# Pooling's edge products moved among the down products, the meta fold taken off TensorE, and two first transposes put later, in a hybrid decoder trunk

### Which function is being tuned?

```python
for layer in range(DEPTH):                      # DEPTH = 2
    if layer % 2 == 0:
        mix = attn_recurrent_mixer(h, ...)
    else:
        mix = multiscale_pool(h, w_pool[j], pool_scale[j])
    h = layer_norm(ALPHA * h + mix, ln_mix_g[layer], ln_mix_b[layer])
    h = layer_norm(ALPHA * h + swiglu(h, w_gate[layer], w_up[layer], w_down[layer]), ...)

def multiscale_pool(h, w_pool, scale):          # windows 2, 4, 8, 16, each on 256 of the columns
    ...                                         # mean of the last w rows, minus the row itself
    d = (mean - hf[..., sl]).astype(h.dtype)
    outs.append(d @ w_pool[g])
    return jnp.concatenate(outs, axis=-1) * scale

def swiglu(h, w_gate, w_up, w_down):
    return (jax.nn.silu(h @ w_gate) * (h @ w_up)) @ w_down      # D_FF = 2816
```

### What does the change do?

The edge products become a function of their own, which TensorE runs behind the third group (`j == 2`) of the down products instead of right behind the band products. ScalarE copies its half of the pooled tile behind two weight splits (`high_w`, `high_d`) instead of ahead of them, VectorE its half behind the third addition of down products. The fold's identity products go: ScalarE copies the second partial sum to the partitions of the first, into a part of `dT` that is free then, and VectorE adds it. At the start of the trunk three tiles are transposed ahead of the first gate products; the other two between the first gate and the first up products.

```diff
+    meta_rest = dT[:, 1, :, :].rearrange("p k t -> p (k t)")
...
-    FIRST = 5
+    FIRST, FIRST_CHUNK = 5, 3
...
-                    pe.wait_ge(n0.lo, 2 * (3, FIRST)[ch])
+                    pe.wait_ge(n0.lo, 2 * (FIRST_CHUNK, FIRST)[ch])
...
                     last.then_inc(gu_psum, 1)
-
-        def down(g):
+                    if ff == 0 and ch == 0 and g == 0:
+                        for j in range(FIRST_CHUNK, FIRST):
+                            n0.turn(pe, j)
+
+        def down(g, edges=()):
...
                 last.then_inc(down_psum, 1)
+                if j == 2:
+                    for tile in edges:
+                        pool_edges(tile)
 
         def pool_d(j):
...
             for k in range(DC):
                 nc.tensor.matmul(banks[:, PB + k // 4, k % 4 * P:(k % 4 + 1) * P], y[:, m, k * P:(k + 1) * P], band[:, k // 2, :],
                                  start=(k % 4 == 0), stop=False)
+
+        def pool_edges(j):
+
+            m = j + 1
             for k in range(DC):
...
-        def fold():
-
-            pe.wait_ge(y_added, downs_to(PAIRS - 2) + 2)
-            for r in (slice(0, N_META), slice(MH, MB)):
-                if r.start:
-                    pe.wait_ge(folded, 1)
-                for half in range(2):
-                    last = nc.tensor.matmul(banks[0:N_META, PB + half, :], ident[r, r], y[r, 0, half * 512:(half + 1) * 512],
-                                            start=(r.start == 0), stop=(r.start > 0))
-                last.then_inc(folded, 1)
-
-        for j in range(FIRST):
+        for j in range(FIRST_CHUNK):
             n0.turn(pe, j)
...
             if g:
-                down(g - 1)
+                down(g - 1, [T - 4 for T, normed, pooled in steps if T - 4 in pooled])
...
-            if g == PAIRS:
-                fold()
             gate_up(2 * g + 1)
... (ScalarE)
             gated(2 * g)
-            for T, normed, pooled in steps:
-                if T - 4 in pooled:
-                    turned_d(T - 4)
             if 2 * g + 2 < NFF:
                 high_w(2 * g + 2)
             if g:
                 high_d(2 * g)
+            for T, normed, pooled in steps:
+                if T - 4 in pooled:
+                    turned_d(T - 4)
+            if g == PAIRS:
+                act.wait_ge(y_added, downs_to(PAIRS - 2) + 2)
+                nc.scalar.activation(meta_rest[0:N_META, :], y[MH:MB, 0, :], ACT.Copy).then_inc(folded, 1)
... (VectorE)
             gated(2 * g)
-            for T, normed, pooled in steps:
-                if T - 4 in pooled:
-                    turned_d(T - 4)
             if g:
                 for j in range(of_pair(g - 1)[0].NJ):
                     add(g - 1, j)
+                    for T, normed, pooled in steps:
+                        if T - 4 in pooled and j == 2:
+                            turned_d(T - 4)
...
                 if g == PAIRS:
-                    dve.wait_ge(folded, 2)
-                    for half in range(2):
-                        nc.vector.tensor_copy(y[0:N_META, 0, half * 512:(half + 1) * 512], banks[0:N_META, PB + half, :])\
-                          .then_inc(unfolded, 1)
-                    dve.wait_ge(unfolded, 2)
+                    dve.wait_ge(folded, 1)
+                    nc.vector.tensor_tensor(y[0:N_META, 0, :], y[0:N_META, 0, :], meta_rest[0:N_META, :], ALU.add)\
+                      .then_inc(unfolded, 1)
+                    dve.wait_ge(unfolded, 1)
```

### Where does the old version spend its time?

One profiled execution on the slowest core, in us unless ns is written; L12 is line 12 of the kernel. 1 busy time (PEld: TensorE's weight loads), 2 busy tenths in 40 slices (PEclk: granted clock), 3 DMA queues, 4 the chain that ended last, 5 costly groups with the idle time before them and its releaser, 6 DMA issues.

```text
span 2577.3 us, 36237 instructions
## 1 busy us (share of the span) xinstructions
PE 2487.5 (97%) x14052; PEld 2140.6 (83%) x14052; DVE 1291.0 (50%) x2494; ACT 848.5 (33%) x1416; POOL 1064.0 (41%) x622
## 2 busy tenths in 40 slices
PE   7999999889999989999999999999999999999997
PEld 7889999667888778899997888888888888888885
DVE  6799999788886423333333333333233332232224
ACT  3685222333443323322222333322333332332222
POOL 1433213454554414444443544444444444454442
PEclk9999999989999999999999999999999999999998
DMA  4101230333333233333232323333323333233331
GB/s 137 34 18 51 85 101 22 107 101 108 98 109 100 85 107 107 114 87 88 88 99 82 89 75 99 90 99 90 99 84 91 87 115 96 86 96 115 107 98 49
DMA packets 274997, 231.39 MB, mean 90 GB/s; under 512 B 10768, under 2 KB 255568, under 8 KB 274832
## 3 DMA queue, kind: packets, MB, share of 16 engines
q1 hardware_dynamic: 266640, 220.59, 28.7%
q10 hardware_dynamic: 8192, 8.52, 0.9%
HBM read 215.81 MB, written 12.71 MB: 89 GB/s over the span
## 4 chain that ended last, share of the span: by engine, by line
PE 59%; DMA 1%; POOL 1%; DVE 0%; ACT 0%; issue 0%; POOLq 0%; SPq 0%; ACTq 0%; DVEq 0%
PE banks L2018 37%; PE banks L2049 19%; PE banks L2085 1%; PE banks L2063 1%; PE banks L1716 1%; PE banks L2072 1%; DMA cq_raw<-in_w_up 0%; DMA last_draw<-in_w_down 0%; PE banks L2040 0%; PE banks L2043 0%; POOL dL L1936 0%; POOL wL L1929 0%; DVE y L2276 0%; PE banks L2096 0%; ACT dH L2148 0%
## 5 line engine op out<-in xcount | busy, mean ns | idle before, releaser
L2018 PE MATMUL banks<-hL,wH 128*128 128x512 f32 (+1 forms) x1760 | 620.6, 353 | 6.4 <-ACT hid L2157 5.2
L1929 POOL TENSOR_TENSOR wL<-cq_raw,wH 128x2048 fp32r<-128x2048 f32 x87 | 405.7, 4663 | 530.0 <-ACT wH L2142 530.0
L2018 PE MATMUL banks<-hH,wL 128*128 128x512 f32 (+1 forms) x1760 | 619.3, 352 | 0.0
L2018 PE MATMUL banks<-hH,wH 128*128 128x512 f32 (+1 forms) x1760 | 617.2, 351 | 0.0
L2250 DVE TENSOR_TENSOR hid<-hid,banks 128x512 f32<-128x512 f32 (+1 forms) x110 | 64.3, 585 | 745.4 <-PE banks L2018 645.9
L2018 PEld LDWEIGHTS banks<-hL,wH 128*128 128x128 f32 x1760 | 332.3, 189 | 56.5 <-ACT hid L2157 6.2
L2018 PEld LDWEIGHTS banks<-hH,wL 128*128 128x128 f32 x1760 | 332.1, 189 | 46.4
L2018 PEld LDWEIGHTS banks<-hH,wH 128*128 128x128 f32 x1760 | 332.8, 189 | 45.0
L1936 POOL TENSOR_TENSOR dL<-last_draw,dH 128x1024 fp32r<-128x1024 f32 x88 | 220.5, 2506 | 333.1 <-ACT dH L2148 333.0
L2276 DVE TENSOR_TENSOR y<-y,banks 128x512 f32<-128x512 f32 (+1 forms) x340 | 232.2, 686 | 196.6 <-PE banks L2049 195.7
L2049 PE MATMUL banks<-dH,hidL 128*128 128x512 f32 x704 | 280.0, 398 | 2.3 <-issue 2.3
(11 more groups left out here) (269 smaller groups left out, 4282.0 us busy)
## 6 DMA issues: line engine op xcount, KB each, us to landing
cq_raw<-in_w_gate SPq DMA_DIRECT2D x88, 512.0 KB, 4.6
cq_raw<-in_w_up SPq DMA_DIRECT2D x88, 512.0 KB, 6.0
last_draw<-in_w_down SPq DMA_DIRECT2D x88, 512.0 KB, 3.4
w_out_part<-in_w_out SPq DMA_DIRECT2D x60, 512.0 KB, 4.0
va<-in_w_in SPq DMA_DIRECT2D x10, 1024.0 KB, 5.4
va<-in_x SPq DMA_DIRECT2D x8, 512.0 KB, 4.3
vg_scratch<-y ACTq DMA_DIRECT2D x32, 128.0 KB, 1.7
y<-in_x SPq DMA_DIRECT2D x8, 512.0 KB, 7.6
```

The source lines that it names most:

```text
L1929: nc.gpsimd.tensor_tensor(wL[:, ff % 2, :, :, :].rearrange("p g k f -> p (g k f)"), raw[:, :, :, :].rearrange("p g k f -> p (g k f)"), wH[ ...
L2018: last = nc.tensor.matmul(banks[:, GU + (2 * q + g) % 3, 0:n], wt[:, ff % 2, g, k, :], h[:, k, a:a + n], start=(k == 0 and part == 0), sto ...
```

### How long did it take before?

| | |
|---|---|
| time before, median of 3 | 2568.9 us (2568.14 to 2572.41) |
| profiled execution | 2579.01 us, span of the trace 2577.3 us |
| TensorE busy | 2487.5 us, 97% of the span |
| granted TensorE clock, mean of the span | 0.987 of full speed |
| VectorE, ScalarE, GpSimd busy | 50%, 33%, 41% |
| share of gate and up products (L2018) in the chain that ended last | 37% |
| share of down products (L2049) | 19% |
| share of mixing (L2085), of band (L2063), of edge products (L2072) | 1%, 1%, 0% |

### Faster or slower?

Run time stayed within half a per cent, up by 0.35%.

The changed kernel takes 2578.7 us (median of 6 runs, 2578.36 to 2584.58), the kernel before 2572.49 us (median of 6, 2568.14 to 2576.78). The ratio is 1.0035, interval 1.0023 to 1.0047: about 9 us slower (5.9 to 12.1); the two medians differ by 6 us.

The account below looks back on a forecast made before the run. TensorE was taken to set the end throughout the trunk, so removed work and new waits show in full. 2568.9 - 7 (removals) + 11.4 (stalls) + 3 (clock falls) - 1 (start) = 2575 us, range 2566 to 2584.

Parts of the forecast that it names:

- 6 x 1.9 = 11.4 us: Six pairs in phases 1 and 2: mixing products wait for ScalarE's late copy, about 1.9 us of TensorE stall each.
- The removals and the start: TensorE's trunk: fold and two clock losses gone, together about 7 us; start of the trunk about 1 us less.
- the fall of the clock behind the fold: After the fold the clock fell to 0.57 for 4 us; about 1.7 us lost, taken as gone.
- one behind the first edge products: Behind the first tile's edge products the clock stood at 0.84 over 10 us; 1.6 us lost, taken as gone.
- The 1 us for the later transposes: Start of the trunk: later transposes delay TensorE 1 to 2 us, absorbed by the wait near 990 us; about 1 us less.
- The wait near 990 us: TensorE's 3 us wait near the trunk's start, followed by a clock of 0.51; expected to absorb the transposes' delay.
- the case that it was wrong: Stall covered, or clock gives back more, as when the 990 us wait's fall is spared: 2560 us; chance of faster 0.08.
- two falls, 3 us, on the new stalls: Some new stalls before the mixing products bring a clock fall of 1.6 us each; two put in, 3 us.
- clock terms, 3.3 us back and 3 us lost: Back: 1.7 us behind the fold, 1.6 us behind the first tile's edge products; lost: 3 us for two falls behind new stalls.

### Why was the prediction right in its direction and main term, and wrong in smaller ones?

**The main cause.** The change made the kernel 0.35% slower because ScalarE's copy of the pooled tile was put behind its split of the down weights. That split can only start when the down products end, and the mixing products, which follow the down products on TensorE at once, wait for the copy. Taken out of the changed kernel, with the copy ahead of the split again, the time went from 1.0035 to 0.998 of the kernel before. Put alone into the kernel before, it cost 0.41%. The traces show the loss in the pooling's stage: from the first band product to the last mixing product it is 573.5 to 575.1 us in the three kernels whose copy comes early, and 588.4 to 588.9 us in the three whose copy comes late. TensorE has no other work in its order there, so each of the six stalls is lost in full.

**The stall was predicted as 6 x 1.9 = 11.4 us, and that is what it cost.** The estimate added a start delay, the split's 1.06 us and the copy's 0.60 us end to end. In the trace of the changed kernel the mixing products start 2.13 us behind the start of the last down product (2.1 to 2.4 us in the six pairs), and 0.23 us where nothing stalls: a delay of 1.9 us in five pairs and 2.1 us in one, 11.5 us in all. The waits in the profile add up to 10.4 us only, because they count from the modelled end of that product, 0.4 us behind its start, where the next product could have started after 0.23 us.

The Trainium skill, "PSUM — Partial Sum Buffer", section "Engine vs sequencer instructions", says that ScalarE's queue is strictly first in, first out, and that matmuls start and complete in program order. The trace agrees: the copy's input was ready at 1487.47 us, yet the copy ran at 1495.63 us, behind a split that had waited 10.33 us, and TensorE ran nothing past the waiting mixing products.

**The removals and the start were predicted to give about 8 us, counting the fall of the clock behind the fold and one behind the first edge products.** With the fold and the start alone the kernel was 0.24% faster, about 6 us (2.8 to 9.5). In the trace of the changed kernel the fold's 3.83 us are gone, and so is the fall of the clock behind it: from the first down product to the first band product it is 436.1 us instead of 441.6. The 1 us for the later transposes is not shown. The wait near 990 us did shrink, from 3.0 to 1.8 us, but the wait ahead of the first gate products grew from 1.2 to 3.6 us; from the first transposes to the end of the wait near 990 us it is 30.3 and 31.6 us in the two traces with the old start, and 31.9 to 33.0 us in the four with the new one. The fall of the clock behind the wait near 990 us is gone too, which the prediction had kept for the case that it was wrong. The start cannot be credited with it: with only the copy moved, so with the old start and a wait of 2.7 us, it was absent as well, and in the changed kernel with the copy put back ahead it came behind a wait of 1.92 us.

**The step that failed is the clock in the pooling.** The prediction put two falls, 3 us, on the new stalls, and counted the fall behind the first tile's edge products as gone. The trace of the changed kernel does have two new falls, but neither is behind a stall: both are right behind the edge products, at 1530.0 and 1574.3 us. So the fall behind the first tile went and two came behind later ones. The edge products' place is not shown to cure or to bring them. With the copy early, the pooling's falls in the traces were one in the kernel before and none with the fold and the start alone (both with the edge products beside the band products), and none with the edge products in their new place. In the three traces with the late copy, 18 stalls were followed by one fall; their 24 tiles of edge products by five, three of these in the old place. Why they came more often with the late copy stays open. That the number of falls was guessed right was luck.

**The edge products' place is worth nothing that these runs resolve.** With the copy early, 0.998 with the new place and 0.9976 with the old one; with the copy late, 1.0035 and 1.0028. Each pair lies within its intervals. The products cost TensorE 1.95 us per tile in either place (in the page before their line has 1% of the chain that ended last, not 0%).

**Where the sum stands.** In the two traces the trunk is 3.9 us longer after the change: 8.0 us less up to the first band product, 13.6 us more from there to the last mixing product, and 1.7 us less behind it, where the trace before has one more fall of the clock (0.91 over 2540 to 2560 us, 1.00 after). Of the 13.6 us the stalls are 11.5. The runs say +6 us by the medians and +9 us (5.9 to 12.1) by the ratio, where the forecast was +6. The falls differ from run to run, but these runs show no lower clock behind the loss: the mean granted clock was 0.9882 over the six runs of the changed kernel and 0.9877 over 30 runs of the kernel before. The forecast's clock terms, 3.3 us back and 3 us lost, nearly cancelled, and so their wrong places hardly moved the sum.

The bubble is also one that repeats. The Trainium skill, "Perfetto Trace Analysis", section "Optimization Strategy", says that the same gap coming again on the engine that should be full can mean that buffers are short. Here it agrees in part: the mixing products do wait for the two banks that the copy empties, but the moved statement, with no bank added, removed all six waits.

### What carries over to other kernels?

When a copy out of PSUM is moved within an engine's order, look at what the instructions ahead of it wait for, not at how long they take: 1.6 us of ScalarE work became a stall because it had to wait for the very products that the consumer follows. Put such a copy ahead of the instruction with the late wait, in the idle time that the timeline shows in brackets (here 10.33 us). Price such a stall by how much later the next product starts (1.9 us here), not by the idle time in brackets (1.7 us). And time the parts of a bundled change one by one: here a gain of about 6 us was hidden under a loss of 10 us.

### What did the runs show of the hardware?

- Edge products (16 or 32 rows by 128, 16 columns) keep TensorE busy in the records for 1.95 us, and still the clock was at its lower level (1.2 of 2.4 GHz) behind some of them: in the changed kernel's trace the down products went from 0.23 to 0.43 us apart. It happened behind two of eight tiles there and with the late copy alone, behind one in the kernel before and in the changed kernel with the edge products put back, and behind none in the two kernels that were faster than before. Each kernel has one trace, so these counts are no rates.
- Of 18 stalls of 1.7 to 2.0 us between down and mixing products, one was followed by the lower clock (5.41 instead of 3.69 us for sixteen mixing products). A stall of this size mostly cost its own delay, about 1.9 us.
- One program's executions differ by more than this change: the kernel before took 2566.61 to 2580.52 us in 30 runs. Its profiled execution lay 6.5 us over its median, enough to make two spans look equal. In the six traces the trunk began between 951.6 and 961.1 us, behind the same code.
